# Reordering the mixers of a two-layer hybrid block: the recurrence first, projections, modulations and part of the output product beside other steps

### What is the reference?

```python
mod = silu(c) @ w_mod + b_mod                  # 6 x 1024 per stream: shift, scale, gate, twice
h = rms_norm(x, norm1_g) * (1 + sc1) + sh1
p = split(h @ w_in)                            # 15 pieces: q, k, v, gates of four mixers
o_ret = retention(p[0:4])                      # two directions, fixed decay for each head
o_gqa = gqa(p[4:7])                            # q, k normalised, rotated; one softmax
o_hg  = hgrn2(p[7:12])                         # recurrence with learned gates, two directions
o_df  = diff_attention(p[12:15])               # softmax_1 - lam * softmax_2
x = x + g1 * (concat(o_ret, o_gqa, o_hg, o_df) @ w_out)
h2 = rms_norm(x, norm2_g) * (1 + sc2) + sh2
x = x + g2 * routed_moe(h2)                    # sigmoid router, 2 of 32 experts for each token
```

### Which lines change?

Within each layer HGRN2 goes first, then retention, GQA, differential attention. The columns of `w_in` are put in a new order, in seven chunks (`CHUNKS`). `PROJ_FIRST` is now the six tiles that the gates need, `PROJ_LEAD` the two GQA query tiles, made while ACT and DVE compute the gates (ACT copies one between the sigmoids and the logarithms, the other after the logarithms). The other 21 projections stand beside the 20 levels, one a level (two beside the first), with GQA's head norms at levels 6 to 10 and all 11 rotations at levels 9 to 19, now one by one instead of in pairs. The 20 later modulations of layer 0 stand beside retention's four heads, every second step of GQA and the first seven steps of differential attention. The head norms of HGRN2 and retention stand beside GQA's first nine steps. The output weights are laid out by mixer, so that the output product can be split: the three finished mixers' part (`outp`, six of eight products for each of eight tiles) stands beside differential attention, at steps 9 to 16 in layer 0 and 1 to 8 in layer 1, and is added to `xT` there; the rest (`out`, two products for each tile) follows at the end.

```diff
+NORMED = [("hg", 0), ("hg", 1), ("ret", 0), ("ret", 1), ("df", 0), ("df", 1)]
+CHUNKS = [
+    [("feat", HQ), ("feat", HQ + 1), ("feat", ZF), ("feat", ZF + 1)],
+    [("feat", ZB), ("feat", ZB + 1), ("feat", GQ), ("feat", GQ + 1)],
+    [("v", 1, t) for t in range(4)],
+    [("feat", GK), ("feat", DQ), ("feat", DQ + 1), ("feat", DK)],
+    [("feat", DK + 1), ("feat", RQ), ("feat", RQ + 1), ("feat", RK)],
+    [("feat", RK + 1)] + [("v", 0, t) for t in range(4)],
+    [("feat", RG), ("feat", RG + 1), ("feat", HG), ("feat", HG + 1)]]
+PROJ_FIRST, PROJ_LEAD, PROJ_BESIDE = PROJECTED[:6], PROJECTED[6:8], PROJECTED[8:]
...
+def side_items(L):
+    df = df_slot(L)
+    slots = [[] for _ in range(2 * df - GQA_SLOT)]
+    for k, item in enumerate(PROJ_BESIDE):
+        slots[k * LEVEL_STEPS // len(PROJ_BESIDE)].append(item)
+    for i in range(3):
+        slots[6].append(("gss", i))
+        slots[8 + i].append(("gsb", i))
+        slots[9 + i].append(("rope", ROPED[i]))
+    for n, f in enumerate(ROPED[3:]):
+        slots[12 + n].append(("rope", f))
+    for x in range(4):
+        slots[GQA_SLOT + 1 + 2 * x].append(("oss", x))
+        slots[GQA_SLOT + 2 + 2 * x].append(("osb", x))
+    if L == 0:
+        at = [RET_SLOT + i for i in range(4)] + [GQA_SLOT + 2 * i for i in range(9)] + [df + i for i in range(7)]
+        for slot, lu in zip(at, MOD_LATER):
+            slots[slot].append(("mod", *lu))
+            slots[slot + 1].append(("mod_rows", *lu))
+            slots[slot + 2].append(("modT", *lu))
+    for f in range(KD):
+        slots[df + (9 if L == 0 else 1) + f].append(("outp", f))
+    return slots
...
 # TensorE
+                def out_product(name, f, mixers):
+                    ps = begin(L, name, f)
+                    ks = [(x, kk) for x in mixers for kk in range(2)]
+                    for n, (x, kk) in enumerate(ks):
+                        mix = featT[:, MIXTILE[x] + kk, lo:TOK]
+                        ins = mm(ps[:, lo:TOK], out_weights(out_base + MIXERS.index(x), kk, f), mix, n == 0, n == len(ks) - 1)
+                    end(ins, (L, name, f))
...
+                        elif what == "outp":
+                            if item[1] == 0:
+                                pe.wait_ge(sem("normed"), L * PER_LAYER["normed"] + 4)
+                                pe.wait_ge(sem("mixed"), L * PER_LAYER["mixed"] + 6)
+                                for n in range(3):
+                                    arrived(out_base + n)
+                            out_product("outp", item[1], ["ret", "gqa", "hg"])
...
-                        if L == 0:
-                            modulation(*MOD_LATER[m])
-                            if m:
-                                mod_turn(*MOD_LATER[m - 1])
+                        side(m)
                     value_product("hg", j)
-                rotate(ROPED_LAST)
                 pe.wait_ge(sem("roped"), L * PER_LAYER["roped"] + len(ROPED))
+                for j in range(2):
+                    for hh in range(2):
...
+                        side(RET_SLOT + 2 * j + hh)
+                    value_product("ret", j)
+                attention("gqa")
                 attention("df")
...
+                arrived(out_base + 3)
                 for f in range(KD):
+                    out_product("out", f, ["df"])
...
 # ScalarE
+                copy_projected(PROJ_LEAD[0])
                 for x in range(4):
                     act.wait_ge(sem("fgate"), L * PER_LAYER["fgate"] + x + 1)
                     st.did(act.activation(fgs[:, x, :], fgs[:, x, :], ACT.Ln), sem("flog"))
+                copy_projected(PROJ_LEAD[1])
+                for m in range(LEVEL_STEPS + 1):
+                    j, lev = divmod(m, LEVELS_ALL)
+                    if m < LEVEL_STEPS and lev:
+                        act.wait_ge(sem("qk_arg"), L * PER_LAYER["qk_arg"] + j * 9 + lev)
+                        arg = qk[:, m % 3, :, lo if lev < 9 else 0:TOK]
+                        st.did(act.activation(arg, arg, ACT.Exp), sem("qk_exp"))
+                    if m:
+                        side(m - 1)
...
 # GpSimd
+                for m in range(LEVEL_STEPS + 2):
+                    if m < LEVEL_STEPS and m % LEVELS_ALL:
+                        level_arguments(m // LEVELS_ALL, m % LEVELS_ALL)
+                    if m >= 2:
+                        side(m - 2)
...
 # VectorE
+                level_factors(0)
+                for m in range(LEVEL_STEPS):
+                    j, lev = divmod(m, LEVELS_ALL)
+                    if m + 1 < LEVEL_STEPS:
+                        level_factors(m + 1)
+                    level_weights(m)
+                    if lev == LEVELS_ALL - 1:
+                        dve.sem_inc(sem("W_ready", "hg"), 2)
+                    side(m)
+                    if lev == LEVELS_ALL - 1:
+                        readout("hg", j)
...
-                    key = (L, "out", f)
-                    wait_full(dve, key)
...
+                    out_add("out", f)
```

More of the change, by code:

```diff
@@ L131, in first_of_chunk @@
[L131 to L160, removed]
+    return CHUNKS[chunk_of(item)[0]][0] == item
@@ new lines, in df_slot @@
+def df_slot(L):
+    return GQA_SLOT + HEADS * len(token_tiles(L)) + 2
+def side_items(L):
[21 more added lines that the diff above has]
+    return slots
@@ L175, in softmax_pair, with side_jobs @@
     return n // len(tts), tts[n % len(tts)]
+def side_jobs(L, slot):
+    jobs = []
+    for item in side_items(L)[slot]:
+        if item[0] in ("mod", "modT"):
+            jobs.append((item[1], item[0], item[2]))
+        elif item[0] != "mod_rows":
+            jobs.append((L, *item))
+    return jobs
 def softmax_jobs(L, name):
@@ new lines, in side @@
+                def side(slot):
+                    for item in side_items(L)[slot]:
+                        what = item[0]
+                        if what in ("feat", "v"):
+                            project(item)
+                        elif what == "gss":
+                            pe.wait_ge(sem("gsq"), L * PER_LAYER["gsq"] + item[1] + 1)
+                            head_squares((L, "gss", item[1]), item[1], 0)
+                        elif what == "gsb":
+                            spread((L, "gsb", item[1]), (L, "gss", item[1]), 2, 0)
+                        elif what == "rope":
+                            rotate(item[1])
+                        elif what == "oss":
+                            head_mean(item[1])
+                        elif what == "osb":
+                            spread((L, "osb", item[1]), (L, "oss", item[1]), 2, lo)
+                        elif what == "mod":
+                            modulation(item[1], item[2])
+                        elif what == "modT":
+                            mod_turn(item[1], item[2])
+                        elif what == "outp":
[5 more added lines that the diff above has]
+                            out_product("outp", item[1], ["ret", "gqa", "hg"])
+                            if item[1] == KD - 1:
+                                release_after(pe, (L, "outp", KD - 1), [out_base + n for n in range(3)])
@@ L1002, in _, with query_square @@
                     copy_projected(item)
-                for i in range(3):
-                    q_lo = lo if i < 2 else 0
+                def query_square(i):
                     if i >= 2:
@@ L1192, in _ @@
                     inverse_root((L, "ss1"))
-                for i in range(3):
-                    inverse_root((L, "gss", i))
                 segs = segments(L)
@@ L1402, in _, with query_norm @@
                     dve.sem_inc(sem("setup_done"), 1)
-                for i in range(3):
-                    mean_of((L, "gss", i), 2, 0)
-                for i in range(3):
+                def query_norm(i):
                     key = (L, "gsb", i)
```

439 lines of the change are left out of this document (190 added, 249 removed).

### Where does the old version spend its time?

The page is one execution under the profiler, slowest core; times in us unless marked ns, Lnnn a source line. Parts: engine busy times, 40 slices in busy tenths (PEclk is TensorE's granted clock), DMA queues, the critical chain, the costliest instruction groups (busy, mean ns, idle before and its releaser), DMA issues. The chain is left out here.

```text
span 2223.4 us, 28547 instructions
## 1 busy us (share of the span) xinstructions
PE 1690.1 (76%) x9586; PEld 925.7 (42%) x9586; DVE 523.3 (24%) x1317; ACT 402.6 (18%) x694; POOL 191.9 (9%) x249
## 2 busy tenths in 40 slices
PE   4897996876975877777774698965685977777784
PEld 3354443543443433333332565433363533334332
DVE  2204116655123110010010304136613110101012
ACT  1312324224030101101001212231311101010111
POOL 0000004400000000000001000014100000000000
PEclk9898998975877999999997698985587999999996
DMA  6920205940145999999995221010035999999993
GB/s 266 321 105 0 76 38 208 383 205 1 38 188 196 400 414 410 408 413 407 410 411 221 108 99 53 38 76 0 1 135 215 409 418 414 415 409 417 415 420 124
DMA packets 87676, 538.40 MB, mean 242 GB/s; under 512 B 13352, under 2 KB 14632, under 8 KB 27584
## 3 DMA queue, kind: packets, MB, share of 16 engines
q1 hardware_dynamic: 71616, 496.65, 54.9%
q0 software_dynamic: 9008, 28.35, 3.9%
q10 hardware_dynamic: 6992, 12.62, 1.5%
HBM read 511.33 MB, written 26.25 MB: 242 GB/s over the span
## 5 line engine op out<-in xcount | busy, mean ns | idle before, releaser
L565 PE MATMUL bank<-ring,featT 128*64 128x256 f32 (+1 forms) x2560 | 369.3, 434 | 101.7 <-DMA ring<-in_w_expert 72.1
L565 PE MATMUL bank<-featT 128*64 128x512 f32 (+5 forms) x1248 | 265.1, 524 | 69.9 <-DVE featT L1827 23.6
L565 PEld LDWEIGHTS bank<-ring,featT 128*64 128x64 f32 x2560 | 175.4, 139 | 284.9 <-DMA ring<-in_w_expert 130.8
L565 PE MATMUL bank<-hT,ring 128*128 128x512 f32 (+1 forms) x672 | 264.5, 552 | 20.4 <-ACT hT L954 18.6
L1822 DVE TENSOR_TENSOR featT<-featT,bank 128x256 f32<-128x256 f32 x64 | 26.9, 421 | 862.6 <-PE bank L565 862.6
L565 PEld LDWEIGHTS bank<-hT,ring 128*128 128x128 f32 x672 | 131.1, 199 | 142.3 <-issue 127.0
L565 PEld LDWEIGHTS bank<-featT 128*64 128x64 f32 (+2 forms) x1248 | 103.9, 155 | 187.6 <-issue 73.8
L565 PE MATMUL bank<-mats,sq 128*128 128x1 f32 (+1 forms) x376 | 71.7, 322 | 65.5 <-SPq L497 27.9
L565 PEld LDWEIGHTS bank<-mats,sq 128*128 128x128 f32 x376 | 70.0, 288 | 74.9 <-ACT sq L1015 28.6
L565 PE MATMUL bank<-scratch 64*128 64x128 f32 (+1 forms) x496 | 55.1, 369 | 59.1 <-DVEq L1578 58.6
L565 PE MATMUL bank<-ring,hT 128*128 128x384 f32 (+1 forms) x256 | 98.5, 543 | 0.0
(11 more groups left out here) (226 smaller groups left out, 1664.9 us busy)
## 6 DMA issues: line engine op xcount, KB each, us to landing
ring<-in_w_expert SPq DMA_DIRECT2D x192, 1024.0 KB, 28.2
featT<-in_w_expert SPq DMA_DIRECT2D x96, 1024.0 KB, 28.6
ring<-in_w_mod SPq DMA_DIRECT2D x48, 1024.0 KB, 9.1
vtok<-in_w_expert SPq DMA_DIRECT2D x32, 1024.0 KB, 27.1
Wst<-in_w_expert SPq DMA_DIRECT2D x32, 1024.0 KB, 27.9
scratch<-in_w_expert SPq DMA_DIRECT2D x32, 1024.0 KB, 28.3
ring<-in_w_in SPq DMA_DIRECT2D x28, 1024.0 KB, 6.9
y_rows<-zeros POOLq DMA_DIRECT2D x1, 12288.0 KB, 49.0
```

Source lines behind the costliest of these rows:

```text
L565: return pe.matmul(out, lhsT, rhs, start=start, stop=stop, skip_group_check=True, **kw)
```

### How long did it take before?

| | |
|---|---|
| median of 3 runs | 2222.89 us (2220.62 to 2223.91) |
| profiled execution | 2225.15 us, its span 2223.4 us |
| mean granted TensorE clock | 0.887 of full speed |
| PE busy | 1690.1 us (76%) |
| DVE busy | 523.3 us (24%) |
| ACT busy | 402.6 us (18%) |
| POOL busy | 191.9 us (9%) |
| HBM read | 511.33 MB, 242 GB/s over the span |

### What was predicted before the run?

Expert blocks wait for DMA weights, unchanged; dense parts are PE-bound beside projections, elsewhere chains with idle PE. Stage lengths gave layer 0 67 us less and layer 1 39 less, -106 in sum: 2117 us, range 2075 to 2170.

### Faster or slower?

The kernel now needs 3.3% less time.

The changed kernel takes 2148.58 us, the median of four runs (2147.13 to 2152.96), against 2222.92 for the kernel before beside it: ratio 0.967, 95% interval 0.9653 to 0.9687. That is 74 us less; the forecast was 106 less. The profiled execution took 2147.13 us, its span is 2145.4, its clock 0.900.

What follows compares the result with a forecast made beforehand.

Steps and rivals of the forecast that it cites:

- Lead and gate chain: Before the levels: 16.8 us from sixth tile to first level, PE idle 2.9 and 9.8; levels start at 129 and 1324.
- the cold start: Layer 1's lead: 9.6 us (23.61 - 14.05) added to 20.9 for two query and two full tiles.
- Level steps: 20 steps with 21 projections, PE-bound: 186.4 us in layer 0, ending at 315.4; 147.3 plus 1.7 in layer 1.
- the second rival: Level chain shows: PE waits for the next level's factors, 13.9 and 29.7 us stay; 2161 us, chance 0.15.
- Retention: Four heads paced by ACT and DVE in turn, 6.5 us each: 36 us in layer 0, 30 in layer 1.
- GQA: Layer 0's GQA with head norms, 69 us, plus nine modulations of 31 us, half hidden: 85 us, bounds 70 and 100.
- its first rival: More is hidden: GQA and differential attention follow PE's own sums, 40 us more gained; 2077 us, chance 0.14.
- the third rival: PE's clock falls to half in GQA and differential attention, moved work costs double: +130, 2247 us, chance 0.05.
- The sentence on the Trainium skill: Throttled is the clock's default and activity releases it; GQA, stripped of projections, may lose its clock.
- Layer 1's GQA: GQA of layer 1, without modulations: 44 us, bounds 35 and 53.
- Differential attention and output: Differential attention 100 us (PE's 92 at full clock) and 52; last norms 8 and 6.6; output rest 15 and 8.5.
- The sum: Layer 0 67 us less, layer 1 39 less, all else unchanged: -106 us, median 2117.

Runs made afterwards that it cites:

- the run with the gate tiles: Changed kernel, squares a step earlier, layer 0's HGRN2 head norms beside retention, layer 1's last four gate tiles moved from level steps to retention: 2111.22 us.
- The bare stage: Layer 0's GQA without modulations, from the changed kernel with its nine modulations in one block behind GQA (2150.54 us); with squares also a step earlier, 2135.07 us.
- every second step, squares early: Changed kernel, but ScalarE squares each finished mixer one GQA step before PE sums the squares: 2125.76 us, ratio 0.9563.
- in a row, squares early: Changed kernel with squares a GQA step earlier and layer 0's nine GQA modulations beside its first nine steps: 2112.61 us, ratio 0.9501.
- the row alone: Changed kernel with layer 0's nine GQA modulations beside its first nine steps instead of every second, squares unmoved: 2138.12 us, ratio 0.9614.
- the run without the output part: Changed kernel, but the whole output product stands at the end again, none beside differential attention: 2180.5 us, ratio 0.981.

### Why was the prediction right and where it was wrong?

**Lead and gate chain.** Layer 0's levels were to start at 129 and started at 127.66. In layer 1 they were to start 61 us after the first projection and started 53.9 after it. The wait before them was 8.60 (9.8 forecast). The term that was too large is the cold start, 9.6 us:

```profile
1226.37 23.92 PE L574 MATMUL bank<-hT,ring 128*128 128x256 f32 x64 [8.86 <-ACT hT L976]
...
1280.23 1.22 PE L574 MATMUL bank<-scratch 64*128 64x128 f32 x8 [8.60 <-DVEq L1585]
```

Two query and two full tiles took 23.92, where 20.9 + 9.6 = 30.5 was taken, so the cold start cost 3.0. It was no dearer before. The 9.6 came from a misread row: the first group of the earlier trace rows, 23.61 us, is not four query tiles. The kernel before starts with two query tiles and two full ones as well, and PE's groups by shape between 1262.8 and 1286.5 show them:

```profile
L565 PE MATMUL bank<-hT,ring 128*128 128x512 f32 x32 | 13.9, 592 | 0.0
L565 PE MATMUL bank<-hT,ring 128*128 128x256 f32 x32 | 9.9, 483 | 8.9 <-ACT hT L954 8.9
```

So most of 23.61 - 14.05 is the price of two wide tiles in place of two narrow ones; against 20.9, the cold start of before is 2.7.

**Level steps.** They end at 315.7 against 315.4 in layer 0, with an earlier start and 1.7 us more; in layer 1 they are 151.1 long against 149 (with the 0.72 of the earlier trace rows for a level's products, in place of 0.6, the sum is 151.2). PE is busy for 98% of both, so the second rival, a visible level chain, is refuted: the factors were a step ahead, as the argument against it said.

**Retention.** 36.35 against 36; 34.75 against 30 in layer 1. A head does less on PE there, but ACT and DVE take the same turns as in the earlier trace rows: 1432.24 to 1438.77, 6.5 us. That the clock of 0.59 makes it long is not shown: the run with the gate tiles had 34.3 at 0.90.

**GQA: the step that failed.** "Nine modulations of 1.92 + 1.02 + 0.48 = 3.4 are 31 us, of which I hide half: 85." It measured 113.0. The bare stage was sized well (69 forecast, 72.6 measured); the nine modulations cost 40.4 us instead of 15.5. The table takes each kernel's GQA less the bare stage with the same squares, and splits the difference. The moved products stand at the lengths of the earlier trace rows, 1.92 a modulation and 1.02 a turn (8 turns fall in the stage, 9 in the last row); the rest of the change in PE's busy time is products that go slower (+) or faster (-), the last column the change of its idle time.

| nine modulations beside GQA, us | cost | products at the lengths of the earlier trace rows | slower or faster | PE idle |
|---|---|---|---|---|
| every second step, with the waits (the change) | 40.4 | 25.4 | +11.6 | +3.4 |
| every second step, squares early | 27.5 | 25.4 | -2.1 | +4.2 |
| in a row, squares early | 16.5 | 26.5 | -8.7 | -1.3 |

Two things were missed. First, nothing to speak of was hidden in PE's pauses: its idle time grew by 3 to 4 us, and even in a row it fell by 1.3 only. The prediction used that very argument (PE takes its list in order) against its first rival and not against its own half. Second, the clock: 0.65 in this stage, where full clock was priced. That is the third rival's mechanism, whose chance was 0.05, in GQA alone. The sentence on the Trainium skill had named that stage (GQA, "stripped of its projections"). The rival's price for nine of its sixteen modulations, 9/16 x 47 = 26, is near what they lost (40.4 - 15.5 = 24.9), but by chance, as only 11.6 of this is slower products; the rest of its price, on differential attention and the output product, didn't come. The argument against the rival, that modulations fill most of the pauses, was wrong in GQA: the four waits of over 2 us stayed. The edits give back more than the 28 us: taking the waits away 22.7 (9.4 their length, 13.3 beyond it, with PE busy 16.2 less for the same products), standing close 11.0 more. With both, the modulations cost 16.5 of 31, the half that was forecast, but not by the way that was forecast: the stage's own products go faster, at clock 0.93 in that half of the stage.

The Trainium skill, page "TensorE: Matmul & The Clock Gate", Part 1, says that the clock gate's ratio was only ever seen at half or at full, never between. The trace agrees: of the eighteen modulations in this stage of the change and of the row alone, eight took 1.92 us, with a granted clock of 1.00 over each, and eight 3.64, with 0.50 or 0.51. Two lie between, 3.18 and 3.21 us at a mean of 0.58 and 0.59, as a change of level inside them would give.

**Layer 1's GQA** has no modulations and took 48.6 against 44, at 0.54, with the same waits for squares; with these gone it is 40.7.

**Differential attention and output.** 99.7 against 100, and 46.3 against 52 in layer 1 (the prediction's own terms there, 53.35 less 10 and plus half of 21, make 53.9 and not 52); the last norms 8.3 and 6.5 (8 and 6.6); the output rest 16.0 and 8.6 (15 and 8.5). Full clock was the bold assumption here, and it nearly held: 0.89 and 1.00. In the run without the output part, 39.2 of work at the end was worth only 18.2 inside, for the most part because the stage's own products go faster beside it.

**The sum.** Layer 0: 28 too little from GQA and 3 from the rest. Layer 1: the lead -7.3, the levels +2.1, retention +4.8, GQA +4.6, differential attention -5.7 against the forecast, which cancel to -1.5; so its 39 came as 40.6 by luck, with five of its terms off. The gain of 74 stands 32 short of the forecast, inside its range; layer 0, at 522.1 us, stayed only 3 below the 525 above which the prediction called itself wrong.

### What carries over to other kernels?

Work that is moved beside a latency-bound stage is not priced by gaps alone: ask which clock that stage will have once its old filler is gone, and whether the engine can reach the moved work while it waits. In these kernels side work paid when it stood close together, so that a part of the stage ran at 0.93 to 0.96 of full clock; at every second step it left the stage at 0.65 to 0.79. Make the inputs of in-order waits a step early as well. With the modulations spread among the waits, each microsecond of wait that was removed gave back 2.4; in the bare stage, about one.

### What did the runs show of the hardware?

Behind waits of 2.66 and 2.24 us on PE the next modulation took 3.64 us, and 1.92 in the kernel without these waits. Two filler products in front of each wait left the modulations as slow as they were (27.2 us for nine against 27.1). Layer 1's retention with four more tiles in it took no longer and its clock rose from 0.68 to 0.90. The same nine modulations with the same neighbours made a stage of 72 us in a row and one of 90 to 93 at every second step. And identical code in layer 0 gave 89.9 us at clock 0.72 in one kernel and 93.3 at 0.67 in another; the same page and part of the Trainium skill says that the point at which the clock changes varies from run to run of one kernel; these two rows agree, as far as two kernels with equal code in that stage can. What sets these changes beyond the rows shown stays open.
